# The down projection of a decoder layer with seven half-width block products in place of eight, for 7 of its 11 weight blocks

## The chip, the core and the metric

One core of one Trainium2 chip runs the whole program. The metric is the device time in microseconds from the launch of the program to its end. All times here are of this one core.

## What is computed

One inference step of one decoder layer for 256 prompt tokens and 8 sample tokens (264 together, D_MODEL = 2048, D_FF = 5632). Two token mixers share an input projection; then an output projection, a SwiGLU feed-forward, a gated embedding add and a final norm. The part of the change, cut from the reference:

```python
h = h + mix @ w_out
gu = _rmsnorm(h, g_ffn) @ w_gate_up
h = h + (jax.nn.silu(gu[..., :D_FF]) * gu[..., D_FF:]) @ w_down
e = _rmsnorm(p_l @ w_ple, g_ple)
h = h + jax.nn.sigmoid(h @ w_ple_gate) * e
```

## The kernel before

**Numbers.** Every fp32 operand of a projection is kept as two half-precision parts, high and low. Each weight tile of 128x128 takes three matmuls: high weight with high tokens (L1523), high weight with low tokens (L1525), low weight with high tokens (L1527). The moving side is always the 264 tokens (TOK), kept feature-major, so that a matmul has 264 columns.

**Blocks.** All weights stream through one pipeline. A block is 128 x 1024 fp32 (512 KB). SyncE loads it into one of 4 raw slots; ScalarE writes its high half, scaled, into one of 8 slots of `hi` (`split`, L553) once TensorE has `used` the block that stood there; VectorE writes the low half into `lo` from raw and hi (`split`, L857); TensorE does 24 matmuls with it (`stream`, L1492). A raw slot is free when VectorE's low half is done (`lo_done`). Each engine runs its own instructions strictly in program order. In a group, ScalarE and VectorE are 4 blocks ahead (AHEAD) of the evacuation of the group before.

**Stages.** In order: input projection, output projection, embedding, feed-forward (`S_FFN`, 22 groups of 8 blocks: gate and up columns), down projection (`S_DOWN`, L133: 4 groups of 512 output columns, 22 blocks each), gate (`S_GATE`). A group sums into four banks of `acc`. In the feed-forward stage `evac_ffn` on VectorE multiplies the sigmoid from ScalarE with the two halves and splits the result into `ff_hi` and `ff_lo`. In the down stage `evac_down` adds the four tiles to `h_all` and splits them into `n_hi` and `n_lo` for the gate; `scale_e` scales the embedding e in between. GpSimd only moves DMAs in the early stages and makes eight subtractions of 128x264 at L542.

## Time and profile before

| | us |
|---|---|
| Three runs | 1207.12, 1204.43, 1206.81 |
| Median | 1206.81 |
| Span of the profiled execution | 1203.2 |
| TensorE busy in it | 1187.4 |
| Down projection in it | 237.6 |

The profile is of one execution. Its span reaches from the first to the last instruction; no other time is recorded for that execution, and the median of the runs is 3.6 us above its span. In the names below PE is TensorE, DVE VectorE, ACT ScalarE, POOL GpSimd. A matmul's own duration (0.28 us) is its latency: starts follow each other faster, since matmuls are pipelined.

### The profile page before, as it was taken

The page shows a single profiled execution, that of the slowest core. Times are in us where ns is not written, and L with a number is a line of the kernel's source. Part 1 is how long each engine was busy: PE and PEld are TensorE (multiplying, and loading weights), DVE is VectorE, ACT ScalarE, POOL GpSimd, SP SyncE. Part 2 cuts the span into 40 slices and gives each one's busy share as a digit, 9 for nine tenths or more (in the row PEclk, how much of TensorE's full clock was granted, in tenths as well). Part 3 has the DMA queues.
Part 4 walks back from the last instruction along what each step waited for, and adds up shares of the span by engine and source line. Part 5 has one row for each costly group of instructions (what it writes and reads, how often), then busy time and mean ns, then how long its engine had stood idle before and what let it go on. Part 6 is the DMA issues. An engine that isn't in the chain of part 4 may idle for free.

```text
span 1203.2 us, 27497 instructions
## 1 busy us (share of the span) xinstructions
PE 1187.4 (99%) x10670; PEld 1032.8 (86%) x10670; DVE 795.1 (66%) x1232; ACT 546.6 (45%) x746; POOL 55.5 (5%) x80
## 2 busy tenths in 40 slices
...
GB/s 260 247 215 167 244 215 189 217 177 199 191 188 177 224 211 173 227 159 217 202 167 222 169 204 214 161 215 182 161 238 172 216 174 211 184 206 192 185 157 72
DMA packets 173255, 234.67 MB, mean 195 GB/s; under 512 B 10674, under 2 KB 111257, under 8 KB 172920
## 3 DMA queue, kind: packets, MB, share of 16 engines
...
q8 instruction: 38, 0.62, 0.2%
...
HBM read 226.89 MB, written 7.43 MB: 195 GB/s over the span
## 4 chain that ended last, share of the span: by engine, by line
PE 89%; DVE 6%; ACT 1%; issue 1%; DMA 1%; POOL 0%; ACTq 0%; DVEq 0%; POOLq 0%
PE acc L1523 28%; PE acc L1527 28%; PE acc L1525 28%; DVE lo L857 2%; ACT hi L553 1%; PE wrk L1674 1%; DMA raw<-in_w_out_dram 1%; DVE big L1048 1%; DMA big<-in_g_head_dram 1%; DVE mix L1112 0%; DVE xe L1163 0%; DVE hid L1303 0%; DVE state L1067 0%; POOL big L490 0%; PE wrk L1887 0%
## 5 line engine op out<-in xcount | busy, mean ns | idle before, releaser
L857 DVE SCALAR_TENSOR_TENSOR lo<-raw,hi 128x1024 f16<-128x1024 f32 x414 | 497.0, 1221 | 217.3 <-ACT hi L553 213.7
L1525 PE MATMUL acc<-nrm,hi 128*128 128x264 f16 x2296 | 633.7, 276 | 0.0
L1523 PE MATMUL acc<-nrm,hi 128*128 128x264 f16 x2296 | 633.7, 276 | 0.0
L1527 PE MATMUL acc<-nrm,lo 128*128 128x264 f16 x2296 | 633.7, 276 | 0.0
L553 ACT ACTIVATE hi<-raw 128x1024 f16<-128x1024 f32 x414 | 424.8, 1052 | 346.1 <-DMA raw<-in_w_gate_up_dram 132.8
L1523 PEld LDWEIGHTS acc<-nrm,hi 128*128 128x128 f16 x2296 | 224.9, 98 | 33.1 <-ACT xe L780 0.2
L1527 PEld LDWEIGHTS acc<-nrm,lo 128*128 128x128 f16 x2296 | 225.0, 98 | 32.7
L1525 PEld LDWEIGHTS acc<-nrm,hi 128*128 128x128 f16 x2296 | 225.0, 98 | 32.5
L1523 PE MATMUL acc<-big,hi 128*128 128x264 f16 x720 | 198.7, 276 | 0.0
L1525 PE MATMUL acc<-big,hi 128*128 128x264 f16 x720 | 198.7, 276 | 0.0
L1527 PE MATMUL acc<-big,lo 128*128 128x264 f16 x720 | 198.7, 276 | 0.0
L568 ACT ACTIVATE gate_t<-acc 128x264 f32<-128x264 f32 x76 | 29.7, 391 | 157.8 <-PE acc L1527 157.8
L1339 DVE SCALAR_TENSOR_TENSOR tg<-acc,gate_t 128x264 f32<-128x264 f32 x44 | 19.0, 432 | 104.6 <-ACT gate_t L568 104.6
L1525 PEld LDWEIGHTS acc<-big,hi 128*128 128x128 f16 x720 | 70.5, 98 | 10.7
L1523 PEld LDWEIGHTS acc<-big,hi 128*128 128x128 f16 x720 | 70.4, 98 | 10.6
L1527 PEld LDWEIGHTS acc<-big,lo 128*128 128x128 f16 x720 | 70.5, 98 | 10.6
L1523 PE MATMUL acc<-mix,hi 128*128 128x264 f16 x256 | 70.7, 276 | 2.0 <-DVE hid L1220 2.0
L1527 PE MATMUL acc<-mix,lo 128*128 128x264 f16 x256 | 70.7, 276 | 0.0
L1525 PE MATMUL acc<-mix,hi 128*128 128x264 f16 x256 | 70.7, 276 | 0.0
L1523 PEld LDWEIGHTS acc<-mix,hi 128*128 128x128 f16 x256 | 25.0, 98 | 6.0 <-DVE lo L857 2.2
L660 ACT ACTIVATE a<-big 128x256 f32<-128x256 f32 x28 | 10.3, 417 | 40.3 <-DVE big L1048 40.3
L1527 PEld LDWEIGHTS acc<-mix,lo 128*128 128x128 f16 x256 | 25.0, 98 | 3.7
...
## 6 DMA issues: line engine op xcount, KB each, us to landing
...
raw<-in_w_down_dram SPq DMA_DIRECT2D x88, 512.0 KB, 4.6
raw<-in_w_in_dram SPq DMA_DIRECT2D x80, 512.0 KB, 4.6
raw<-in_w_out_dram SPq DMA_DIRECT2D x32, 512.0 KB, 4.6
raw<-in_w_ple_gate_dram SPq DMA_DIRECT2D x32, 512.0 KB, 4.7
state<-in_state_hgrn_dram POOLq DMA_DIRECT2D x8, 512.0 KB, 6.1
out_new_hgrn_sample_dram<-state POOLq DMA_DIRECT2D x8, 512.0 KB, 5.0
...
```

What stands on the lines that cost most here:

```text
L553: nc.scalar.activation(hi[:, st.hl_slot(j), :], raw[:, st.raw_slot(j), :], ACT.Copy, scale=WSCALE).then_inc(hi_done, 1)
L568: nc.scalar.activation(gate_t[:, n, :], acc[:, n, 0:TOK], ACT.Sigmoid, scale=c).then_inc(gate_ready, 1)
L660: last = nc.scalar.activation(to[:, :, :, a], k[:, a, :, :, a], ACT.Copy)
L857: stt(lo[:, st.hl_slot(j), :], raw[:, st.raw_slot(j), :], WSCALE, hi[:, st.hl_slot(j), :], ALU.mult, ALU.subtract).then_inc(lo_done, 1)
L1048: last = tt(x[:, :, at, own], x[:, :, at, own], f[:, :, at, other, 0:1].to_broadcast(shape), ALU.mult)
L1339: stt(tg32[:, n, :], acc[:, n, 0:TOK], C_FFN, gate_t[:, n, :], ALU.mult, ALU.mult).then_inc(acc_free, 1)
L1523: mm(out, wh, x_hi[:, kt, :], start=first, stop=False)
L1525: mm(out, wh, x_lo[:, kt, :], start=False, stop=False)
L1527: last = mm(out, wl, x_hi[:, kt, :], start=False, stop=final)
L1674: last = mm(out[:, h * P:(h + 1) * P].rearrange("p (a n k) -> p a n k", a=2, k=size), k_pack[:, h, :], right, start=True, stop=True)
```

## The change

The down projection gets a class of its own, `Strassen`, with 8 groups of 256 output columns (2 tiles) and 11 blocks each. A block is now 4 row tiles x 2 column tiles. In each group the blocks 0 to 6 are "fast", 7 to 10 "plain"; they come in the order 7, 0, 1, 8, 2, 3, 9, 4, 5, 6, 10. The tokens are cut in two halves of 132 (HALF_TOK).

For a fast block, the product of a 2x2 arrangement of weight tiles with a 2x2 arrangement of (feature tile, token half) is computed from seven products in place of eight. Four products need sums of weight tiles, four need sums of the right side (`T1` to `T4`). Each product is 3 matmuls of 132 columns for each of two row pairs (`product`, `fast_block`). A plain block has 24 matmuls of 264 columns as before.

- A fast block has two items in `hi` and `lo`: "left", three tiles for each row pair, 768 elements wide, from raw; and "sums", 1024 wide, from one of two fp32 buffers `sums` (in `big` and `xe`).
- The sums: VectorE makes the first two (`first_sums`, one instruction of 512 elements), GpSimd the third (256 elements, from the first) and the fourth (256 elements, from the third). ScalarE's high half of "sums" waits for `sum_done`. Then VectorE makes the low half.
- The right side: after each of the first 14 feed-forward groups GpSimd makes `T1` to `T4` (132 elements each) and their low half (528), ScalarE the high half (`high_t`).
- A group sums the products into three banks, and two sets of banks alternate. `take_p1` on ScalarE copies one product out, `evac_down` on VectorE combines them; it stands six items behind the start of the next group (DOWN_AHEAD).
- The loops of this stage are written out, on every engine.

```diff
@@ -130,8 +130,57 @@
 S_FFN = Stage(S_PLE, DFF // 256, 8, dmas=2)
-S_DOWN = Stage(S_FFN, 4, FT // BLOCK_KT, vstep=24)
...
...
+    def __init__(self, prev, groups, order, n_fast):
+        self.groups, self.order, self.n_fast, self.bpg = groups, order, n_fast, len(order)
+        self.b0, self.v0, self.t_end, self.a_end = prev.b_end, prev.v_end, prev.t_end, prev.a_end
+        self.l0 = list(prev.l_end)
+        self.items = [(g, j, part) for g in range(groups) for j in range(self.bpg)
+                      for part in (("left", "sums") if self.fast(j) else ("plain",))]
+        self.per_group = len(self.items) // groups
+        self.raws = groups * self.bpg
+        self.b_end = self.b0 + len(self.items)
+        self.v_end = self.v0 + len(self.items)
+        self.l_end = [n + self.raws // RAW_SLOTS for n in self.l0]
...
+        return self.items.index((g, j, "sums")) - sum(p != "sums" for _, _, p in self.items[:self.items.index((g, j, "sums"))])
+DOWN_FAST = 7
+FAST_FFN = 2 * DOWN_FAST
+DOWN_AHEAD = 6
+S_DOWN = Strassen(S_FFN, 8, (7, 0, 1, 8, 2, 3, 9, 4, 5, 6, 10), DOWN_FAST)
+S_GATE = Stage(S_DOWN, 4, 8, narrow=True)
...
@@ -449,11 +518,19 @@
-            with sp.Fori(0, S_DOWN.groups) as i:
-                for j in range(S_DOWN.bpg):
-                    load(S_DOWN, i, j, std(w_down)(i, j))
+            for r in range(S_DOWN.raws):
+                g, j = divmod(r, S_DOWN.bpg)
+                if r < RAW_SLOTS:
+                    sp.wait_ge(lo_done, S_FFN.b_end - RAW_SLOTS + r + 1)
+                else:
+                    sp.wait_ge(lo_done, S_DOWN.split_through(r - RAW_SLOTS))
+                k, s = 4 * S_DOWN.order[j], S_DOWN.raw_slot(r)
+                sp.dma_start(raw[:, s, :].rearrange("p (k n) -> p k n", k=4), w_down[:, k:k + 4, g * 256:(g + 1) * 256])\
+                    .then_inc(landed[s], 16)
...
@@ -541,6 +618,43 @@
+            def right_sums(i):
+                pool.wait_ge(acc_free, S_FFN.tile(i, 4))
+                nc.gpsimd.tensor_tensor(t1, r12, r11, ALU.subtract).then_inc(t_chain, 1)
+                nc.gpsimd.tensor_tensor(t3, r12, r22, ALU.add)
+                pool.wait_ge(t_chain, i * 2 + 1)
+                nc.gpsimd.tensor_tensor(t2, t1, r22, ALU.add).then_inc(t_chain, 1)
+                pool.wait_ge(t_chain, i * 2 + 2)
+                nc.gpsimd.tensor_tensor(t4, r21, t2, ALU.subtract).then_inc(t_ready, 1)
+                pool.wait_ge(t_hi, i + 1)
+                fx = slice(3 * HALF_TOK, 7 * HALF_TOK)
+                nc.gpsimd.tensor_tensor(fx_lo[:, bass.ds(i, 1), fx], t32.unsqueeze(1), fx_hi[:, bass.ds(i, 1), fx], ALU.subtract)\
+                    .then_inc(t_done, 1)
+            right_sums(0)
+            with pool.Fori(1, FAST_FFN) as i:
+                pool.wait_ge(t_done, i)
+                right_sums(i)
+            for r in range(S_DOWN.raws):
+                g, j = divmod(r, S_DOWN.bpg)
+                if not S_DOWN.fast(j):
...
+                    pool.wait_ge(lo_done, S_DOWN.b0 + [n for n, it in enumerate(S_DOWN.items) if it[2] == "sums"][c - 2] + 1)
+                pool.wait_ge(landed[s], 16 * S_DOWN.landed(r))
+                w = raw[:, s, :].rearrange("p (a q n) -> p q a n", a=2, q=4)
+                l12, l11 = w[:, 0], w[:, 2]
+                to = sums[c % 2].rearrange("p (q a n) -> p q a n", q=4, a=2)
+                pool.wait_ge(sum_chain, 2 * c + 1)
+                nc.gpsimd.tensor_tensor(to[:, 2], l11, to[:, 0], ALU.subtract).then_inc(sum_chain, 1)
+                pool.wait_ge(sum_chain, 2 * c + 2)
+                nc.gpsimd.tensor_tensor(to[:, 3], l12, to[:, 2], ALU.subtract).then_inc(sum_done, 1)
         @block.scalar
...
@@ -552,6 +666,34 @@
+            def split_down(n):
+                g, j, part = S_DOWN.items[n]
+                r = g * S_DOWN.bpg + j
+                src, dst = raw[:, S_DOWN.raw_slot(r), :], hi[:, S_DOWN.hl_slot(n), :]
+                if part == "sums":
+                    c = S_DOWN.sums_before(g, j)
+                    act.wait_ge(sum_done, c + 1)
+                    src = sums[c % 2]
+                else:
+                    act.wait_ge(landed[S_DOWN.raw_slot(r)], 16 * S_DOWN.landed(r))
+                if part == "left":
+                    src, dst = (x.rearrange("p (a x) -> p a x", a=2)[:, :, 0:3 * P] for x in (src, dst))
+                act.wait_ge(used, S_DOWN.b0 + n - HL_SLOTS + 1)
+                nc.scalar.activation(dst, src, ACT.Copy, scale=WSCALE).then_inc(hi_done, 1)
...
+            def take_p1(g):
+                act.wait_ge(used, S_DOWN.b0 + (g + 1) * S_DOWN.per_group)
+                act.wait_ge(e_rstd if g == 0 else down_sum, max(g, 1))
+                nc.scalar.activation(d32[:, 0:HALF_TOK], down_bank(g, 0)[:, 2 * HALF_TOK:3 * HALF_TOK], ACT.Copy)\
+                    .then_inc(p1_ready, 1)
...
+            def high_t(i):
+                act.wait_ge(t_ready, i + 1)
+                nc.scalar.activation(fx_hi[:, bass.ds(i, 1), 3 * HALF_TOK:7 * HALF_TOK], t32.unsqueeze(1), ACT.Copy).then_inc(t_hi, 1)
...
@@ -790,14 +932,23 @@
             group(S_FFN, 0, lambda: gates(S_FFN, 0, range(2), C_FFN), done=3 + len(FFN_SPLITS), late=1)
-            with act.Fori(1, S_FFN.groups - 1) as i:
+            with act.Fori(1, FAST_FFN + 1) as i:
...
@@ -857,14 +1008,39 @@
+            def first_sums(g, j):
+                r, c = g * S_DOWN.bpg + j, S_DOWN.sums_before(g, j)
+                dve.wait_ge(landed[S_DOWN.raw_slot(r)], 16 * S_DOWN.landed(r))
+                if c >= 2:
+                    dve.wait_ge(lo_done, S_DOWN.b0 + [n for n, it in enumerate(S_DOWN.items) if it[2] == "sums"][c - 2] + 1)
+                w = raw[:, S_DOWN.raw_slot(r), :].rearrange("p (a q n) -> p q a n", a=2, q=4)
+                to = sums[c % 2].rearrange("p (q a n) -> p q a n", q=4, a=2)
+                tt(to[:, 0:2], w[:, 3].unsqueeze(1).to_broadcast([P, 2, 2, P]), w[:, 1:3], ALU.subtract).then_inc(sum_chain, 1)
+            def split_down(n):
+                g, j, part = S_DOWN.items[n]
+                if part == "left":
+                    first_sums(g, j)
+                src, high, low = raw[:, S_DOWN.raw_slot(g * S_DOWN.bpg + j), :], hi[:, S_DOWN.hl_slot(n), :], lo[:, S_DOWN.hl_slot(n), :]
+                if part == "sums":
+                    src = sums[S_DOWN.sums_before(g, j) % 2]
+                if part == "left":
+                    src, high, low = (x.rearrange("p (a x) -> p a x", a=2)[:, :, 0:3 * P] for x in (src, high, low))
+                dve.wait_ge(hi_done, S_DOWN.b0 + n + 1)
+                stt(low, src, WSCALE, high, ALU.mult, ALU.subtract).then_inc(lo_done, 1)
...
@@ -1333,19 +1509,26 @@
+                if fast and not (isinstance(i, int) and i == 0):
+                    dve.wait_ge(t_ready, i)
...
@@ -1371,28 +1558,44 @@
+            def evac_down(g):
+                dve.wait_ge(used, S_DOWN.b0 + (g + 1) * S_DOWN.per_group)
+                ht = HALF_TOK
+                h1, h2, h12 = h_all[:, 2 * g, :], h_all[:, 2 * g + 1, :], h_all[:, 2 * g:2 * g + 2, :].rearrange("p k t -> p (k t)")
+                u2, u4, u3, u5 = a32[:, 0, 0:ht], d32[:, ht:2 * ht], d32[:, 2 * ht:3 * ht], d32[:, 3 * ht:4 * ht]
+                bank0, bank1, bank2 = (down_bank(g, n) for n in range(3))
+                stt(h2, bank1[:, 0:TOK], C_FF, h2, ALU.mult, ALU.add)
+                dve.wait_ge(p1_ready, g + 1)
+                link(tt(u2, d32[:, 0:ht], bank1[:, 2 * ht:3 * ht], ALU.add))
+                link(tt(d32[:, ht:3 * ht].rearrange("p (q t) -> p q t", q=2), u2.unsqueeze(1).to_broadcast([P, 2, ht]),
+                        bank2[:, 0:2 * ht].rearrange("p (q t) -> p q t", q=2), ALU.add))
+                tt(u5, u3, bank2[:, 0:ht], ALU.add)
+                stt(h1, bank0[:, 0:TOK], C_FF, h1, ALU.mult, ALU.add).then_inc(down_free, 1)
+                dve.wait_ge(down_free, g + 1)
+                stt(h12, d32, C_FF, h12, ALU.mult, ALU.add).then_inc(down_sum, 1)
...
+                dve.wait_ge(down_chain, g + 1)
+                stt(nl, h12, HSCALE, nh, ALU.mult, ALU.subtract).then_inc(n_ready, 1)
+            def scale_e(k):
+                tt(e_all[:, k, :], e_all[:, k, :], rstd_bc, ALU.mult).then_inc(e_ready, 1)
+            at = AHEAD
+            for g in range(S_DOWN.groups):
+                upto = (g + 1) * S_DOWN.per_group + DOWN_AHEAD
+                while at < min(upto, len(S_DOWN.items)):
+                    split_down(at)
+                    if at % S_DOWN.per_group in (9, 12):
+                        scale_e(2 * g + (at % S_DOWN.per_group == 12))
+                    at += 1
+                if g == S_DOWN.groups - 1:
+                    for j in range(AHEAD):
+                        split(S_GATE, 0, j)
+                evac_down(g)
...
@@ -1875,8 +2078,62 @@
-            with pe.Fori(0, S_DOWN.groups) as i:
-                stream(S_DOWN, i, ff_hi, ff_lo, ready=lambda j: pe.wait_ge(ff_ready, j + 1))
+            PLACE = {"P2": (0, 0), "P3": (0, 1), "P1": (0, 2), "P4": (1, 0), "P6": (1, 2), "P5": (2, 0), "P7": (2, 1)}
+            def product(g, name, wh, wl, group, right, start, stop):
+                bank, at = PLACE[name]
+                out = down_bank(g, bank)[:, at * HALF_TOK:(at + 1) * HALF_TOK]
+                cols = slice(RIGHT[right] * HALF_TOK, (RIGHT[right] + 1) * HALF_TOK)
+                mm(out, wh, fx_hi[:, group, cols], start=start, stop=False, skip_group_check=True)
+                mm(out, wh, fx_lo[:, group, cols], start=False, stop=False, skip_group_check=True)
+                return mm(out, wl, fx_hi[:, group, cols], start=False, stop=stop, skip_group_check=True)
+            def fast_block(g, j):
+                u = S_DOWN.order[j]
+                for part, products in (("left", (("P2", 0, "R21"), ("P4", P, "T4"), ("P1", 2 * P, "R11"))),
+                                       ("sums", (("P5", 0, "T1"), ("P7", 2 * P, "T3"), ("P6", 4 * P, "T2"), ("P3", 6 * P, "R22")))):
+                    n = S_DOWN.item(g, j, part)
+                    pe.wait_ge(lo_done, S_DOWN.b0 + n + 1)
+                    wh, wl = hi[:, S_DOWN.hl_slot(n), :], lo[:, S_DOWN.hl_slot(n), :]
+                    for a in range(2):
+                        for name, at, right in products:
+                            cols = slice(at + a * (4 * P if part == "left" else P), at + a * (4 * P if part == "left" else P) + P)
+                            last = product(g, name, wh[:, cols], wl[:, cols], 2 * u + a, right,
+                                           start=name == "P5" and a == 0 and j == 1,
+                                           stop=name in ("P1", "P5", "P6", "P7") and a == 1 and j == S_DOWN.bpg - 2)
+                    last.then_inc(used, 1)
...
+                    for kk in range(4):
+                        cols, k = slice(kk * 256 + t * P, kk * 256 + (t + 1) * P), 4 * S_DOWN.order[j] + kk - 2 * FAST_FFN
+                        mm(out, wh[:, cols], ff_hi[:, k, :], start=j == 0 and kk == 0, stop=False, skip_group_check=True)
+                        mm(out, wh[:, cols], ff_lo[:, k, :], start=False, stop=False, skip_group_check=True)
+                        last = mm(out, wl[:, cols], ff_hi[:, k, :], start=False, stop=j == S_DOWN.bpg - 1 and kk == 3, skip_group_check=True)
```

How the engines' orders change in the down projection. On VectorE in the loop of before, around a scaling of e (L1389; the rows of ISA and REGISTER_ALU compute the next wait's value):

```order
L857 SCALAR_TENSOR_TENSOR lo<-raw,hi 128x1024 [waits hi_done]
L856 REGISTER_ALU
L857 SCALAR_TENSOR_TENSOR lo<-raw,hi 128x1024 [waits hi_done]
L1389 ISA
L1389 TENSOR_TENSOR xe<-xe,gate_t 128x264
L856 REGISTER_ALU
L857 SCALAR_TENSOR_TENSOR lo<-raw,hi 128x1024 [waits hi_done]
L1389 ISA
```

On VectorE in a group of after, two fast blocks (L1019 is `first_sums`, L1032 the low half, first of left, then of sums; L1585 is `scale_e`) and a plain one:

```order
L1019 TENSOR_TENSOR big<-raw 128x512 [waits lo_done,landed0]
L1032 SCALAR_TENSOR_TENSOR lo<-raw,hi 128x2x384 [waits hi_done]
L1032 SCALAR_TENSOR_TENSOR lo<-big,hi 128x1024 [waits hi_done]
L1585 TENSOR_TENSOR xe<-xe,gate_t 128x264
L1032 SCALAR_TENSOR_TENSOR lo<-raw,hi 128x1024 [waits hi_done]
L1019 TENSOR_TENSOR xe<-raw 128x512 [waits lo_done,landed2]
L1032 SCALAR_TENSOR_TENSOR lo<-raw,hi 128x2x384 [waits hi_done]
L1032 SCALAR_TENSOR_TENSOR lo<-xe,hi 128x1024 [waits hi_done]
```

Each block had one instruction; a fast one now has three, and the third waits for ScalarE before the next block's first can run. The same stretch on ScalarE (L684, high halves):

```order
L684 ACTIVATE hi<-raw 128x2x384 [waits used,landed2]
L684 ACTIVATE hi<-xe 128x1024 [waits used,sum_done]
L684 ACTIVATE hi<-raw 128x2x384 [waits used,landed3]
L684 ACTIVATE hi<-big 128x1024 [waits used,sum_done]
L684 ACTIVATE hi<-raw 128x1024 [waits used,landed0]
L690 ACTIVATE tg<-ps 128x132 [waits e_rstd,used]
```

The high half of each sums item waits for `sum_done`, which GpSimd sends; before, every row there waited for a landed block and a used slot. GpSimd in the same stage, where it had nothing before:

```order
L654 TENSOR_TENSOR big<-raw,big 128x256 [waits sum_chain,landed1,lo_done]
L656 TENSOR_TENSOR big<-raw,big 128x256 [waits sum_chain]
L654 TENSOR_TENSOR xe<-raw,xe 128x256 [waits sum_chain,landed2,lo_done]
L656 TENSOR_TENSOR xe<-raw,xe 128x256 [waits sum_chain]
L654 TENSOR_TENSOR big<-raw,big 128x256 [waits sum_chain,landed3,lo_done]
```

GpSimd's first difference (L654) waits for VectorE's sums, its second (L656) for its first (both by `sum_chain`).

## Rows read from the trace of the kernel before

**Rows 1.** The page's head: span; busy time, share and count of TensorE
```profile
span 1203.2 us, 27497 instructions
...
PE 1187.4 (99%) x10670; PEld 1032.8 (86%) x10670; DVE 795.1 (66%) x1232; ACT 546.6 (45%) x746; POOL 55.5 (5%) x80
```

**Rows 2.** The page's chain that ended last, by engine
```profile
PE 89%; DVE 6%; ACT 1%; issue 1%; DMA 1%; POOL 0%; ACTq 0%; DVEq 0%; POOLq 0%
```

**Rows 3.** Stretches: feed-forward, down projection, 298 to 305 us, the end
```profile
core 0: us, PE busy (x) PEld busy (x) DVE busy (x) ACT busy (x) POOL busy (x), PEclk, DMA share, GB/s
386.40:862.05 475.65, 475.65 (x4227) 413.62 (x4227) 288.81 (x354) 203.47 (x236) 5.61 (x6) 1.00 0.62 196
862.05:1099.65 237.60, 237.60 (x2113) 206.65 (x2112) 130.46 (x152) 93.46 (x91) 0.00 (x0) 1.00 0.57 195
298.00:305.00 7.00, 5.04 (x46) 4.18 (x44) 6.39 (x13) 2.90 (x3) 0.00 (x0) 1.00 0.31 93
1193.30:1203.20 9.90, 0.87 (x5) 0.27 (x3) 3.38 (x8) 3.33 (x5) 0.00 (x0) 0.50 0.59 218
```

**Rows 4.** Groups by line in the down projection: busy us, mean ns | idle
```profile
L1523 PE MATMUL acc<-big,hi 128*128 128x264 f16 x704 | 194.3, 276 | 0.0
...
L1378 DVE SCALAR_TENSOR_TENSOR hid<-acc,hid 128x264 f32 (+1 forms) x15 | 6.5, 433 | 7.1 <-PE acc L1527 7.1
```

**Rows 5.** Order of time, one block in the down projection: start us, us
```profile
1032.36 1.06 ACT L553 ACTIVATE hi<-raw 128x1024 f16<-128x1024 f32 x1 [1.64 <-PE acc L1527]
...
1033.44 1.23 DVE L857 SCALAR_TENSOR_TENSOR lo<-raw,hi 128x1024 f16<-128x1024 f32 x1 [1.47 <-ACT hi L553]
```

**Rows 6.** Order of time on TensorE: first and last of 32 narrow matmuls, then a wide one
```profile
129.27 0.17 PE L1762 MATMUL wrk<-q,s 128*128 128x2 f16 x1
...
130.05 0.16 PE L1763 MATMUL wrk<-q,mix 128*128 128x1 f16 x1
130.08 0.27 PE L1527 MATMUL acc<-nrm,lo 128*128 128x264 f16 x1
```

**Rows 7.** VectorE's groups by line and shape, whole span
```profile
L1348 DVE TENSOR_TENSOR big<-a,big 128x528 f32 x20 | 14.2, 708 | 3.0
...
L1346 DVE TENSOR_SCALAR big<-a 128x528 f32 x20 | 8.7, 435 | 3.0 <-DVE a L1343 3.0
...
L1163 DVE TENSOR_TENSOR xe<-xe 128x512 f32<-128x512 f32 x6 | 4.2, 692 | 0.2
L1025 DVE SCALAR_TENSOR_TENSOR big<-acc,gate_t 128x128 f32<-128x128 f32 x16 | 3.9, 286 | 2.0 <-ACT gate_t L568 1.4
```

**Rows 8.** Order of time around GpSimd's subtractions (L542), 384 to 397 us
```profile
384.90 0.42 ACT L790 ACTIVATE nrm<-a 128x264 f16<-128x264 f32 x1
...
385.03 0.72 POOL L542 TENSOR_TENSOR nrm<-tg,nrm 128x264 f16<-128x264 f32 x1 [1.94 <-ACT nrm L790]
...
388.16 1.23 DVE L857 SCALAR_TENSOR_TENSOR lo<-raw,hi 128x1024 f16<-128x1024 f32 x1 [1.41 <-ACT hi L553]
...
388.83 1.10 POOL L542 TENSOR_TENSOR nrm<-tg,nrm 128x264 f16<-128x264 f32 x1 [1.94 <-ACT nrm L790]
...
391.29 1.21 DVE L857 SCALAR_TENSOR_TENSOR lo<-raw,hi 128x1024 f16<-128x1024 f32 x1
...
391.58 1.47 POOL L542 TENSOR_TENSOR nrm<-a,nrm 128x264 f16<-128x264 f32 x1 [1.65 <-ACT nrm L790]
...
392.43 0.48 DVE L1326 SCALAR_TENSOR_TENSOR tg<-hid,gf,wrk 128x264 f32<-128x264 f32 x1
...
393.44 0.76 POOL L542 TENSOR_TENSOR nrm<-tg,nrm 128x264 f16<-128x264 f32 x1 [0.39 <-ACT nrm L790]
...
394.34 1.23 DVE L857 SCALAR_TENSOR_TENSOR lo<-raw,hi 128x1024 f16<-128x1024 f32 x1 [0.29 <-ACT hi L553]
...
395.01 1.10 POOL L542 TENSOR_TENSOR nrm<-a,nrm 128x264 f16<-128x264 f32 x1 [0.81 <-ACT nrm L790]
```

**Rows 9.** Order of time on VectorE after two feed-forward groups
```profile
820.40 4.62 DVE L857 SCALAR_TENSOR_TENSOR lo<-raw,hi 128x1024 f16<-128x1024 f32 x4
...
867.94 4.56 DVE L857 SCALAR_TENSOR_TENSOR lo<-raw,hi 128x1024 f16<-128x1024 f32 x4
```

**Rows 10.** The page's DMA issues of the down weights: KB each, us to landing
```profile
raw<-in_w_down_dram SPq DMA_DIRECT2D x88, 512.0 KB, 4.6
```

More of the change, by code:

```diff
@@ L579, in group @@
                 else:
-                    for j in range(min(AHEAD, nxt.bpg)):
-                        split(nxt, 0, j)
+                    for n in range(AHEAD):
+                        split_down(n)
                 evac()
@@ L792, in _ @@
             group(S_FFN, 0, lambda: gates(S_FFN, 0, range(2), C_FFN), done=3 + len(FFN_SPLITS), late=1)
-            with act.Fori(1, S_FFN.groups - 1) as i:
+            with act.Fori(1, FAST_FFN + 1) as i:
+                group(S_FFN, i, lambda: gates(S_FFN, i, range(2), C_FFN), between=lambda: high_t(i - 1))
+            with act.Fori(FAST_FFN + 1, S_FFN.groups - 1) as i:
                 group(S_FFN, i, lambda: gates(S_FFN, i, range(2), C_FFN))
@@ L797, in _ @@
             nc.scalar.activation(rstd_bc, rstd_bc, ACT.Sqrt).then_inc(rstd_ready, 1)
-            with act.Fori(0, S_DOWN.groups - 1) as i:
-                group(S_DOWN, i, lambda: None)
-            group(S_DOWN, S_DOWN.groups - 1, lambda: None, S_GATE)
+            at = AHEAD
[7 more added lines that the diff above has]
+                        split(S_GATE, 0, j)
+                take_p1(g)
             act.wait_ge(e_ready, KT)
@@ L867, in group @@
                         between(n)
+                if nxt is not None:
+                    for n in range(AHEAD):
+                        split_down(n)
                 evac()
@@ new lines, in scale_e @@
+            def scale_e(k):
+                tt(e_all[:, k, :], e_all[:, k, :], rstd_bc, ALU.mult).then_inc(e_ready, 1)
+            at = AHEAD
+            for g in range(S_DOWN.groups):
+                upto = (g + 1) * S_DOWN.per_group + DOWN_AHEAD
+                while at < min(upto, len(S_DOWN.items)):
+                    split_down(at)
+                    if at % S_DOWN.per_group in (9, 12):
+                        scale_e(2 * g + (at % S_DOWN.per_group == 12))
+                    at += 1
+                if g == S_DOWN.groups - 1:
+                    for j in range(AHEAD):
+                        split(S_GATE, 0, j)
+                evac_down(g)
@@ new lines, in plain_block @@
+            def plain_block(g, j):
+                n = S_DOWN.item(g, j, "plain")
+                pe.wait_ge(lo_done, S_DOWN.b0 + n + 1)
+                pe.wait_ge(ff_ready, 2 * S_DOWN.order[j] + 2)
+                wh, wl = hi[:, S_DOWN.hl_slot(n), :], lo[:, S_DOWN.hl_slot(n), :]
+                for t in range(2):
+                    out = down_bank(g, t)[:, 0:TOK]
+                    for kk in range(4):
[3 more added lines that the diff above has]
+                        last = mm(out, wl[:, cols], ff_hi[:, k, :], start=False, stop=j == S_DOWN.bpg - 1 and kk == 3, skip_group_check=True)
+                last.then_inc(used, 1)
```

136 lines of the change are left out of this document (89 added, 47 removed).

## The prediction

> **What bounds the kernel now.** I read the page's head first, then the chain that ended last, then busy time by stage, then one block's life in the down projection. The reader is to see in the head that TensorE is busy for 1187 of the 1203.2 us of the span [rows 1]; in the chain, that 89% of what ended last is TensorE [rows 2]; and by stage, that the down projection is 237.60 us in which TensorE is busy for all 237.60, at granted clock 1.00, with VectorE at 130.46, ScalarE at 93.46 and GpSimd at nothing [rows 3]. Its work is 3 x 704 = 2112 matmuls of 264 columns [rows 4], so one takes 237.60 / 2112 = 112.5 ns. A weight block of 24 matmuls lasts 2.70 us. In it ScalarE needs 1.06 us for the high half, VectorE starts 0.02 us after that and needs 1.23 us for the low half [rows 5]. Both then wait for TensorE: the two splits are well hidden today. What the change is worth is therefore decided by two paces: TensorE's new one, and that of whatever prepares the blocks.
>
> **TensorE's new work.** A fast block (56 of 88, seven in each of eight groups) is seven products of 6 matmuls with 132 columns, 42 in all; a plain block (32) keeps 24 of 264. That is 2352 narrow and 768 wide matmuls. No row has 132 columns in half precision. From below, matmuls of 1 and 2 columns, each with its own 128x128 weight load, start every 25 ns: 32 of them lie between 129.27 and 130.08 us [rows 6]. So reloading weights twice as often does not bound a narrow matmul. From above there is the wide one, 112.5 ns. Its columns take 264 / 2.4 GHz = 110.0 ns and 2.5 ns are left over; with 132 columns that makes 55.0 + 2.5 = 57.5 ns, which I take. TensorE then needs 2352 x 57.5 ns + 768 x 112.5 ns = 135.2 + 86.4 = 221.6 us, or 2.42 us for a fast block: 16.0 us less than today. This would be the whole gain if the blocks came in time.
>
> **What a fast block now costs before TensorE may have it.** The order on the engines shows it. VectorE makes two of the four sums, splits the left part, then stands at the split of the sums; that waits for ScalarE's high half of the sums, which waits for GpSimd's second difference, which waits for its first, which waits for VectorE's two sums. The next block's first sums are queued behind the waiting split, so nothing of the next block's chain can begin. The period of a fast block is thus one trip round the loop. Its parts:
> - First sums, 512 elements on VectorE: 0.69 us by the row of that size [rows 7].
> - Left split on VectorE, 768 elements. Between 264 and 1024 elements VectorE adds 1.04 ns an element (0.43 to 1.23 us), so 1.23 - 256 x 1.04 ns = 0.96 us. Free-running instructions on VectorE start 0.08 us before the end of the one before (391.29 + 1.21 against 392.43), so it runs from 0.61 to 1.57 us.
> - GpSimd's first difference, 256 elements. Nearest are its 264-element instructions: 0.72 and 0.76 us when undisturbed. Three others took 1.10, 1.47 and 1.10 us, and each was under way while VectorE ran a low-half split with two inputs in SBUF. All three ended 0.54 to 0.55 us after that split did (389.39 and 389.93; 392.50 and 393.05; 395.57 and 396.11), however long they had overlapped [rows 8]. I read this as GpSimd being held off its operands until the split is over. The left split is such an instruction and starts ahead of it, so the difference ends at 1.57 + 0.53 = 2.10 us.
> - GpSimd's second difference: VectorE is idle now, so 0.72 us, and a hand-over on its own engine of 0.06 us (my choice between the 0.03 us of VectorE on itself and the 0.08 us from ScalarE to GpSimd at 385.03 [rows 8]): 2.88 us.
> - ScalarE's high half of 1024 elements: hand-over 0.08, then 1.06 us: 4.02 us. Its left part and its plain blocks, at most 1.06 us each, are done beside VectorE's low halves and the next first sums.
> - VectorE's low half of the sums: hand-over 0.03, then 1.23: 5.28 us; the next first sums start 0.08 earlier. **Period 5.20 us against TensorE's 2.42.**
>
> **The sum.** Today TensorE goes from the feed-forward stage into the down projection at 862.06 us. VectorE is then in the evacuation and the row norm of the stage before, and its next split starts at 867.94 [rows 9]: 5.9 us. Four items are split by then, TensorE's work for them is 2.7 + 1.04 + 1.38 + 1.04 = 6.2 us, so that time is covered, but it counts from there for VectorE. Left: one sums split 1.14; 54 fast blocks x 5.20 = 280.8; 31 plain blocks at VectorE's back-to-back pace of (4.62 - 1.22) / 3 = 1.135 us [rows 9], 35.2; seven group evacuations of eight instructions (twice 0.29 for 132 columns, three times 0.43 for 264, 0.71 + 0.43 + 0.71 for 528 [rows 4, 7]), with overlaps and six hand-overs 3.7 us each, 25.9; sixteen scalings of e at 0.34, 5.4; TensorE's last plain block 2.7. Together 5.9 + 1.1 + 280.8 + 35.2 + 25.9 + 5.4 + 2.7 = **357.0 us against 237.6, or 119.4 more.** The eighth evacuation lies beside the gate stage's first blocks.
>
> Edits at nothing: the four GpSimd sums and ScalarE's high half in the first fourteen feed-forward groups. VectorE has 288.81 of 475.65 us busy there [rows 3]. The wait that ScalarE gets stands before its split of block 6. GpSimd is held by VectorE's first splits, those from 820.40 to 825.02 in the group shown [rows 9], of which the last may end some 3 us later, near 828; TensorE, 2.70 us a block, comes to block 6 only near 833. Without that cover it would be up to 3 us in each of thirteen groups, 39 us. Loads: a raw slot is refilled in 4.6 us [rows 10], while three more blocks take at least 7.5 us.
>
> The profiled execution's span is 1203.2 us; the median of the three times is 3.6 above it, which I keep. 1203.2 + 119.4 + 3.6 = 1326.2, I say 1326.
>
> **The rivals.**
> - *GpSimd is not held* by the left split (chance 0.12). Then its first difference ends at 0.77 + 0.72 = 1.49, the period is 4.59 us, and the time 1326 - 54 x 0.61 = 1293. Against it are the three ends in [rows 8]. With 0.6 us for each difference it would be 1280.
> - *The chain is dearer* (0.18). GpSimd's second difference at the longest row, 1.47 us, gives a period of 5.95 and 1367 us. Or the clock falls: TensorE would idle up to 2.7 us in each fast block. A gap of 2.2 us at 301 us left the clock at 1.00, while it stood at 0.50 in the last 9.9 us, where only 0.87 were busy [rows 3]. At half clock all through, TensorE would need 2 x 221.6 = 443 us, 206 more than now: 1412. It would then hardly idle, so I expect at most part of it.
> - *The blocks come in time*, TensorE sets the pace, and the change gains 16.0 us: 1191 (0.03). That is the other side. It decides where the period falls below 5.20 - 119.4 / 54 = 2.99 us. First sums and low half alone are 0.69 + 1.23 - 0.08 = 1.84, so both differences, ScalarE's 1.06 us and all hand-overs would have to pass in 1.15. Only two differences for next to nothing do that. For it speaks only that the four engines' own busy times would fit.
> - *The blocks come in time and narrow matmuls cost more* than their columns (0.05). If each took 81 ns, the stage would last 190.5 + 86.4 = 276.9 us, 39 more than now: 1246. The 25 ns of [rows 6] speak against it. It also needs a period under 3.71 us.
>
> The Trainium skill ("TensorE: Matmul & The Clock Gate", on the back-to-back issue gap) puts a sustained pair of weight load and matmul at about 81 ns for 128 columns. This case's trace has the load hidden down to 25 ns a pair, so I give that rule only the chance above.
>
> **How the numbers follow.** Forecast 0.62, GpSimd not held 0.12, dearer 0.18, narrow matmuls dear 0.05, in time 0.03. The range takes in the forecast, the rival of 1293 and its cheaper variant, and the 1367 us with a part of the clock's loss: 1275 to 1385. Outside lie the two cheap-chain rivals and the far end of the clock's, near 0.15. About 0.2% (2.4 us) is what a measurement of this kernel can tell from no change. Slower by more 0.96, within it 0.01, faster 0.03.
>
> **What would show it.** In the down stage: TensorE busy near 222 of some 357 us; narrow matmuls starting every 57.5 ns; one fast block every 5.2 us; VectorE's largest idle time before the low half of the sums, ended by ScalarE, some 2.5 us each; ScalarE's before its high half of the sums, ended by GpSimd; GpSimd's first difference near 1.3 us and its second near 0.72. I am wrong if GpSimd's first difference ends before the left split does, if its 256-element instruction is far from 0.72 us, or if TensorE's clock leaves 1.00 in this stage.

## The result, and the profile after

The changed kernel takes 1327.36 us (median of 4 runs, 1326.16 to 1330.02) against 1206.2 us for the kernel before in the same comparison: ratio 1.1011, 95% interval [1.0995, 1.1028]. The forecast was 1326 us, in the range 1275 to 1385. The profiled execution took 1330.02 us with a span of 1328.2.

The page's head and its chain, which answer to [rows 1] and [rows 2]:

```profile
span 1328.2 us, 29592 instructions
...
PE 1212.4 (91%) x11678; PEld 1062.2 (80%) x11678; DVE 900.3 (68%) x1360; ACT 595.4 (45%) x824; POOL 227.8 (17%) x262
...
PE 63%; DVE 15%; POOL 8%; ACT 6%; issue 5%; DMA 2%; POOLq 0%; ACTq 0%; SPq 0%; DVEq 0%
```

TensorE's share of the chain fell from 89% to 63%; VectorE, GpSimd, ScalarE and the issue time between them hold a third of it. The stretches say where that is (feed-forward, down projection, gate stage; columns as in [rows 3]):

```profile
386.40:861.86 475.46, 475.46 (x4229) 413.24 (x4227) 302.81 (x356) 211.53 (x251) 70.23 (x80) 1.00 0.63 194
861.86:1219.49 357.63, 261.31 (x3124) 235.97 (x3123) 219.32 (x278) 130.97 (x151) 108.08 (x108) 0.90 0.40 126
1219.49:1328.20 108.71, 95.18 (x830) 81.86 (x827) 77.47 (x135) 44.58 (x57) 0.00 (x0) 0.95 0.50 160
```

The span grew by 125.0 us: the feed-forward stage 475.46 against 475.65 (-0.2), the down projection 357.63 against 237.60 (+120.0, forecast 357.0), the gate stage 108.71 against 1203.20 - 1099.65 = 103.55 (+5.2, for which the forecast had nothing). In the down projection TensorE's busy 261.31 us and its waits make up the whole:

```profile
PE ps L2088 <- DVE lo L1032: 96.3, 63, 2.5
```

63 waits of up to 2.5 us (1.5 in the mean), all for VectorE's low half, at 56 fast blocks. One block's trip round the loop, VectorE, then GpSimd, then ScalarE, each in order of time:

```profile
1006.26 0.68 DVE L1019 TENSOR_TENSOR xe<-raw 128x512 f32<-128x512 f32 x1
1006.87 0.95 DVE L1032 SCALAR_TENSOR_TENSOR lo<-raw,hi 128x768 f16<-128x768 f32 x1
1010.32 1.23 DVE L1032 SCALAR_TENSOR_TENSOR lo<-xe,hi 128x1024 f16<-128x1024 f32 x1 [2.51 <-ACT hi L684]
1011.47 0.69 DVE L1019 TENSOR_TENSOR big<-raw 128x512 f32<-128x512 f32 x1
```
```profile
1007.12 1.28 POOL L654 TENSOR_TENSOR xe<-raw,xe 128x256 f32<-128x256 f32 x1 [7.88 <-DVE xe L1019]
1008.48 0.72 POOL L656 TENSOR_TENSOR xe<-raw,xe 128x256 f32<-128x256 f32 x1
```
```profile
1009.24 1.06 ACT L684 ACTIVATE hi<-xe 128x1024 f16<-128x1024 f32 x1 [7.07 <-POOL xe L656]
```

VectorE's first sums start at 1006.26, the next block's at 1011.47: 5.20 us by the unrounded times, which is the period of the loop. GpSimd's two differences are of one size, and the first takes 1.28 us against 0.72: it starts at 1007.12, inside VectorE's left split (to 1007.82), and ends 0.58 us after it. The means of all 54 say the same:

```profile
L654 POOL TENSOR_TENSOR big<-raw,big 128x256 f32<-128x256 f32 x27 | 34.6, 1283 | 123.1 <-DVE big L1019 123.1
L654 POOL TENSOR_TENSOR xe<-raw,xe 128x256 f32<-128x256 f32 x27 | 34.3, 1271 | 120.0 <-DVE xe L1019 120.0
L656 POOL TENSOR_TENSOR xe<-raw,xe 128x256 f32<-128x256 f32 x27 | 19.6, 725 | 2.1
```

### The profile page after: what moved, and what is told of

The parts are those of the page before. It is cut to its first block, busy times and chain, and to the rows that moved or that the text cites. A ratio compares the mean times of both kernels' runs of the same rounds, so it can differ in the third digit from the quotient of the medians.

```text
span 1328.2 us, 29592 instructions
## 1 busy us (share of the span) xinstructions
PE 1212.4 (91%) x11678; PEld 1062.2 (80%) x11678; DVE 900.3 (68%) x1360; ACT 595.4 (45%) x824; POOL 227.8 (17%) x262
## 4 chain that ended last, share of the span: by engine, by line
PE 63%; DVE 15%; POOL 8%; ACT 6%; issue 5%; DMA 2%; POOLq 0%; ACTq 0%; SPq 0%; DVEq 0%
PE ps L1726 20%; PE ps L1730 20%; PE ps L1728 20%; DVE lo L1032 5%; ACT hi L684 4%; POOL big L654 3%; POOL xe L654 3%; DVE lo L1008 2%; POOL big L656 1%; POOL xe L656 1%; DVE big L1019 1%; DVE xe L1019 1%; DMA raw<-in_w_ple_gate_dram 1%; DMA raw<-in_w_in_dram 1%; ACT hi L667 1%
## 5 line engine op out<-in xcount | busy, mean ns | idle before, releaser
L1726 PE MATMUL ps<-nrm,hi 128*128 128x264 f16 x2296 | 634.8, 276 | 4.2 <-ACT gate_t L710 3.4
L1728 PE MATMUL ps<-nrm,hi 128*128 128x264 f16 x2296 | 634.8, 276 | 0.0
L1730 PE MATMUL ps<-nrm,lo 128*128 128x264 f16 x2296 | 634.8, 276 | 0.0
L1008 DVE SCALAR_TENSOR_TENSOR lo<-raw,hi 128x1024 f16<-128x1024 f32 x326 | 401.7, 1255 | 128.7 <-ACT hi L667 125.0
L667 ACT ACTIVATE hi<-raw 128x1024 f16<-128x1024 f32 x326 | 334.8, 1052 | 181.3 <-DMA raw<-in_w_gate_up_dram 105.2
L1726 PEld LDWEIGHTS ps<-nrm,hi 128*128 128x128 f16 x2296 | 225.0, 98 | 38.2 <-ACT gate_t L710 3.6
L1730 PEld LDWEIGHTS ps<-nrm,lo 128*128 128x128 f16 x2296 | 225.2, 98 | 33.0
L1728 PEld LDWEIGHTS ps<-nrm,hi 128*128 128x128 f16 x2296 | 225.2, 98 | 32.8
L2088 PE MATMUL ps<-big,hi 128*128 128x132 f16 x784 | 162.7, 241 | 96.3 <-DVE lo L1032 96.3
L2089 PE MATMUL ps<-late,hi 128*128 128x132 f16 x784 | 162.2, 240 | 0.0
L2090 PE MATMUL ps<-big,lo 128*128 128x132 f16 x784 | 162.0, 240 | 0.0
L1032 DVE SCALAR_TENSOR_TENSOR lo<-raw,hi 128x768 f16<-128x768 f32 (+1 forms) x88 | 92.2, 1054 | 1.3 <-ACT hi L684 1.3
L654 POOL TENSOR_TENSOR big<-raw,big 128x256 f32<-128x256 f32 x28 | 35.4, 1263 | 278.8 <-DVE big L1019 278.8
L1032 DVE SCALAR_TENSOR_TENSOR lo<-big,hi 128x1024 f16<-128x1024 f32 x28 | 34.3, 1225 | 69.5 <-ACT hi L684 69.5
L1032 DVE SCALAR_TENSOR_TENSOR lo<-xe,hi 128x1024 f16<-128x1024 f32 x28 | 34.2, 1223 | 67.8 <-ACT hi L684 67.8
L684 ACT ACTIVATE hi<-raw 128x768 f16<-128x768 f32 (+1 forms) x88 | 77.5, 905 | 5.1 <-DMA raw<-in_w_down_dram 5.1
L684 ACT ACTIVATE hi<-xe 128x1024 f16<-128x1024 f32 x28 | 29.6, 1056 | 111.8 <-POOL xe L656 111.8
```

The costliest lines, as they stand in the source:

```text
L654: nc.gpsimd.tensor_tensor(to[:, 2], l11, to[:, 0], ALU.subtract).then_inc(sum_chain, 1)
L667: nc.scalar.activation(hi[:, st.hl_slot(j), :], raw[:, st.raw_slot(j), :], ACT.Copy, scale=WSCALE).then_inc(hi_done, 1)
L684: nc.scalar.activation(dst, src, ACT.Copy, scale=WSCALE).then_inc(hi_done, 1)
L1008: stt(lo[:, st.hl_slot(j), :], raw[:, st.raw_slot(j), :], WSCALE, hi[:, st.hl_slot(j), :], ALU.mult, ALU.subtract).then_inc(lo_done, 1)
L1032: stt(low, src, WSCALE, high, ALU.mult, ALU.subtract).then_inc(lo_done, 1)
L1726: mm(out, wh, x_hi[:, kt, :], start=first, stop=False)
```

## The experiments

All times are medians (of two runs in experiments 1 to 4, four in 5 to 7, ten in 8); each ratio, with its 95% interval, is against the kernel before on the same chip (1205.3 us for the first four, 1205.43 us for the others). In the edits, `-` is the changed kernel and `...` stands for what is left out.

**1. The left split ahead of the first sums.** Does GpSimd's first difference wait for VectorE's split?

```diff
-                if part == "left":
-                    first_sums(g, j)
...
                 stt(low, src, WSCALE, high, ALU.mult, ALU.subtract).then_inc(lo_done, 1)
+                if part == "left":
+                    first_sums(g, j)
```

> Only VectorE's order changes: the left split now stands ahead of the first sums, so nothing of VectorE runs beside GpSimd's first difference. Theory (GpSimd is held off by the left split): the first difference (L654 before) falls from 1.28 to 0.72 us like the second, but the left split's 0.87 us now lies in the loop. Period 0.87 + 0.68 + 0.17 + 0.72 + 0.08 + 0.72 + 0.03 + 1.06 + 0.03 + 1.15 = 5.51 us against 5.20, total about 1344 us. Rival (the first difference is slow by its own shape or operands): it stays at 1.28, period 6.07, total about 1374 us.

1345.12 us, ratio 1.116 [1.1128, 1.1193]. GpSimd's pair, now with nothing of VectorE's beside it:

```profile
1004.46 0.73 POOL L654 TENSOR_TENSOR big<-raw,big 128x256 f32<-128x256 f32 x1 [3.98 <-DVE big L1019]
1005.27 0.73 POOL L656 TENSOR_TENSOR big<-raw,big 128x256 f32<-128x256 f32 x1
```

The first difference fell from 1.28 to 0.73 us, so those 0.55 us were time behind the split. The kernel is slower all the same, because the split now stands in the loop by itself, with 0.87 us (its 0.95 less the 0.08 by which the next instruction overlaps it). The period is 5.51 us, as expected; that is 54 x 0.31 = 17 us more, and 17.8 were measured.

**2. No weight sums.** The four sums are left out, and the second item of a fast block is split from raw as it lies, so the products that need sums get wrong weights; every matmul and split stays.

```diff
-                if part == "sums":
-                    c = S_DOWN.sums_before(g, j)
-                    act.wait_ge(sum_done, c + 1)
-                    src = sums[c % 2]
-                else:
-                    act.wait_ge(landed[S_DOWN.raw_slot(r)], 16 * S_DOWN.landed(r))
+                act.wait_ge(landed[S_DOWN.raw_slot(r)], 16 * S_DOWN.landed(r))
...
```

> Leaves out all four weight sums: the sums items are split from the raw block itself, so the output is not the down projection. TensorE's instructions are those of the changed kernel. Theory (the preparation loop sets the pace, a narrow matmul costs 57.5 ns): VectorE needs 2.0 us for a fast block, TensorE 2.42, so the stage falls from 357.6 to about 222 us and the total to about 1191 us, clock 1.00. Rival (narrow matmuls cost about 81 ns each and were hidden by the loop): stage 277 us, total about 1246 us.

1192.55 us, ratio 0.9894 [0.9866, 0.9923]. Its down projection and gate stage:

```profile
864.80:1087.66 222.86, 222.08 (x3122) 210.59 (x3120) 188.93 (x225) 139.82 (x153) 0.00 (x0) 1.00 0.68 211
1087.66:1191.20 103.54, 93.33 (x830) 81.13 (x827) 75.11 (x133) 42.47 (x55) 0.00 (x0) 0.96 0.47 149
```

and some narrow matmuls in order of time:

```profile
1000.04 0.22 PE L2063 MATMUL ps<-big,hi 128*128 128x132 f16 x1
1000.10 0.22 PE L2064 MATMUL ps<-late,hi 128*128 128x132 f16 x1
1000.16 0.22 PE L2065 MATMUL ps<-big,lo 128*128 128x132 f16 x1
1000.22 0.22 PE L2063 MATMUL ps<-big,hi 128*128 128x132 f16 x1
1000.27 0.22 PE L2064 MATMUL ps<-late,hi 128*128 128x132 f16 x1
1000.33 0.22 PE L2065 MATMUL ps<-big,lo 128*128 128x132 f16 x1
```

One starts every 57.5 ns, as forecast, and TensorE's work for the stage is 222.1 us (forecast 221.6). The seven products do save their 15 us (222.86 against 237.60); what costs 135 us more is the forming of the sums. The whole gains only 12.8 us, because this run enters the stage 2.8 us later (864.80 against 862.05): TensorE's clock fell once near 305 us, long before the changed stage (last section). The Trainium skill ("TensorE: Matmul & The Clock Gate", on the back-to-back issue gap) has about 81 ns for a sustained pair of weight load and matmul of 128 columns; here the measurement decides, at 57.5 ns for 132 columns with a new weight tile each.

**3. All four sums on VectorE.** GpSimd's loop over the sums goes; the hand-overs to GpSimd and back go, and VectorE gets 0.85 us more work in a block.

```diff
                 tt(to[:, 0:2], w[:, 3].unsqueeze(1).to_broadcast([P, 2, 2, P]), w[:, 1:3], ALU.subtract).then_inc(sum_chain, 1)
+                dve.wait_ge(sum_chain, 2 * c + 1)
+                tt(to[:, 2], w[:, 2], to[:, 0], ALU.subtract).then_inc(sum_chain, 1)
+                dve.wait_ge(sum_chain, 2 * c + 2)
+                tt(to[:, 3], w[:, 0], to[:, 2], ALU.subtract).then_inc(sum_done, 1)
...
```

> The third and fourth sums move from GpSimd to VectorE, behind the first two. Theory (the trip over GpSimd is in the loop): two instructions of 0.42 us and two hand-overs of 0.03 replace 1.28 + 0.72 + 0.28 us, and the left split lies beside ScalarE's high half: period 1.59 + 0.03 + 1.06 + 0.03 + 1.15 = 3.86 us against 5.20, total about 1327 - 54 x 1.34 = 1255 us. Rival (VectorE's own work is what counts): 0.9 us more for each of 54 blocks, total about 1376 us.

1256.57 us, ratio 1.0426 [1.0383, 1.0468], against 1255 expected. Moving work onto the busiest of the helpers took 71 us off the changed kernel. The stage, and two groups of VectorE's instructions in it:

```profile
863.70:1149.15 285.45, 240.94 (x3125) 217.24 (x3124) 265.18 (x386) 131.02 (x151) 0.00 (x0) 0.97 0.51 158
```
```profile
L1020 DVE SCALAR_TENSOR_TENSOR lo<-xe,hi 128x1024 f16<-128x1024 f32 x28 | 34.2, 1223 | 6.9 <-ACT hi L668 6.9
...
L1007 DVE TENSOR_TENSOR xe<-raw,xe 128x256 f32<-128x256 f32 x27 | 11.5, 425 | 0.9
```

The idle time ahead of the sums' low half fell from 67.8 to 6.9 us for each of the two buffers: VectorE hardly waits any more and is busy for 265 of 285 us. Two group evacuations lie 35.93 us apart (976.41 and 1012.34) against 45.29 in the changed kernel, 1.34 us less for each of seven fast blocks: a period of 3.86 us, as expected. A difference takes it 0.425 us against GpSimd's 0.725.

**4. First sums one item ahead.** GpSimd keeps its two differences, but VectorE no longer queues the next block's sums behind the split that waits; the first sums get a semaphore of their own.

```diff
-                if part == "left":
+                if n == 1:
                     first_sums(g, j)
+                if n + 1 < len(S_DOWN.items) and S_DOWN.items[n + 1][2] == "left" and n > 0:
+                    first_sums(*S_DOWN.items[n + 1][:2])
...
```

> VectorE makes the first sums of the next fast block one item earlier, ahead of the low half on which it waits, so that two blocks' chains overlap; GpSimd's differences stay. Theory with the hold (GpSimd moves only while VectorE waits, some 1.1 us of operand time a block besides VectorE's 2.63): period about 4.0 us, 3.7 to 4.4, total about 1262 us. Without the hold: VectorE's 2.63 us or TensorE's 2.42 us would set the pace, total 1190 to 1200 us. If the queue order were not the cause at all: no change, 1327 us.

1265.55 us, ratio 1.05 [1.0461, 1.054], against 1262 expected. So half of the loss was that queue order. The evacuations lie 37.03 us apart, so that the mean period is 4.02 us, inside the 3.7 to 4.4 expected if the two engines hold each other off, and far from the 2.63 expected if they do not. Much of the other half shows where both engines now work at once, VectorE first, then GpSimd:

```profile
999.69 1.21 DVE L1034 SCALAR_TENSOR_TENSOR lo<-big,hi 128x1024 f16<-128x1024 f32 x1
1000.82 1.48 DVE L1034 SCALAR_TENSOR_TENSOR lo<-raw,hi 128x768 f16<-128x768 f32 x1
```
```profile
999.93 1.55 POOL L654 TENSOR_TENSOR xe<-raw,xe 128x256 f32<-128x256 f32 x1 [1.93 <-DVE xe L1019]
1001.56 1.32 POOL L656 TENSOR_TENSOR xe<-raw,xe 128x256 f32<-128x256 f32 x1
```

They take turns: VectorE ends at 1000.90, GpSimd 0.58 us later at 1001.48, VectorE 0.82 us later at 1002.30, GpSimd 0.58 us later at 1002.88. The left split, 0.95 us alone, takes 1.48. Over the stage its mean is 1332 ns, VectorE's first sums take 839 ns in place of 684, and GpSimd's four groups have means from 1295 to 1336. The Trainium skill ("SBUF — State Buffer", the section on SBUF's two separate sides) calls the pair of ports that the two engines share an exclusive lock, which the engine that starts first holds for its whole instruction; the alternation, in which each ends 0.58 or 0.82 us after the other, agrees.

**5. The gate's sigmoids ahead of two late splits.** On the 5.2 us of the gate stage (below).

```diff
-            group(S_GATE, 0, lambda: gates(S_GATE, 0, range(TPG), C_H))
+            group(S_GATE, 0, lambda: gates(S_GATE, 0, range(TPG), C_H), late=2)
```

> The changed kernel with one edit in the gate stage: ScalarE issues the gate's sigmoids of group 0 ahead of the splits of the last two of gate group 1's four weight blocks, instead of behind all four. Theory (the late landing of those blocks holds the sigmoid back, and the sigmoid holds TensorE): the 3.63 us wait of TensorE at 1240.98 goes, and with it the 3.4 us of matmuls at half clock behind it, which cost some 1.7 us; the gate stage falls from 108.7 us to about 103.6 us and the time from 1327 to about 1322 us. Rival (the late landing stops TensorE whatever the order, since gate group 1's matmuls want those same blocks): the wait moves to the matmuls of these blocks and the time stays at 1327 us, within 1 us.

`late=2` lets ScalarE issue the sigmoids ahead of the last two of the four splits that stood before them. 1330.48 us, ratio 1.1036 [1.1018, 1.1055]: no gain, and neither the 1322 nor the 1327 us that were expected; the interval overlaps that of the changed kernel. The waits of TensorE from 1215 us to the end, in the changed kernel and then here:

```profile
PE ps L1726 <- ACT gate_t L710: 3.4, 1, 3.4
```
```profile
PE ps L2144 <- DVE big L1639: 1.8, 1, 1.8
PE ps L1726 <- DVE lo L1008: 1.4, 1, 1.4
...
PE ps L1726 <- ACT gate_t L710: 0.2, 1, 0.2
```

The wait for the sigmoid fell from 3.4 to 0.2 us; others of 1.4 and 1.8 us came later in the stage, and it lasts 107.7 us in place of 108.7. The theory was right on the wait and wrong on its worth.

**6 to 8. Four or five fast blocks of eleven, sums one item ahead.** Spread between plain blocks. In 6 and 8 VectorE makes all four sums as in experiment 3; in 7 GpSimd keeps the last two as in experiment 4.

```diff
-DOWN_FAST = 7
-S_DOWN = Strassen(S_FFN, 8, (7, 0, 1, 8, 2, 3, 9, 4, 5, 6, 10), DOWN_FAST)
+DOWN_FAST = 4
+S_DOWN = Strassen(S_FFN, 8, (4, 0, 5, 6, 1, 7, 2, 8, 9, 3, 10), DOWN_FAST)
...
```

For experiment 8 the lines are `DOWN_FAST = 5` and `(5, 0, 6, 1, 7, 2, 8, 3, 9, 4, 10)`.

> Four of the eleven weight blocks of a group in seven products instead of seven of eleven, in the order fast, plain, fast, plain and so on, with all four weight sums on VectorE and formed one item ahead of their use. Theory (the serial loop of VectorE and GpSimd was the bound; where it fits beside TensorE the saved matmul time is gained): TensorE has 4 x 2.42 + 7 x 2.70 = 28.6 us for a group and 228.5 us for the stage, 9 us under the kernel before; VectorE has 4 x 3.52 + 7 x 1.135 + 3.63 + 0.69 = 26.4 us for a group, which is less; the time is about 1197 us, against 1205 before. Rival (blocks of both kinds cannot be had in time even so, because the operands of a fast block form a chain of 4.6 us through VectorE, ScalarE and VectorE again): 1206 to 1225 us, with waits of TensorE at the fast blocks.

> As the kernel with four fast blocks, but the third and fourth sums stay on GpSimd, also formed one item ahead. Theory (GpSimd's use of its operands and VectorE's two-operand work exclude each other, so the work of both adds up): VectorE 4 x 2.63 + 7 x 1.135 + 3.63 + 0.69 = 22.8 us and GpSimd's 4 x 1.1 us of sums on top gives 27.1 us for a group, under TensorE's 28.6 us: about 1197 us, the same as with all sums on VectorE. Rival (the later hand-over through GpSimd keeps the operands late, as in the changed kernel): 1205 to 1225 us.

> Five of eleven blocks fast, all sums on VectorE, one item ahead. Theory: TensorE has 5 x 2.42 + 6 x 2.70 = 28.3 us for a group (226.2 us for the stage), VectorE 5 x 3.52 + 6 x 1.135 + 4.3 = 28.7 us: VectorE is the bound again by a little, 229.8 us for the stage, about 1198 to 1200 us, that is no better than four blocks. If the count of saved columns alone decided, it would be 1194 us; if VectorE's operand work is dearer in this mix, 1205 us or more.

| | time us | ratio [95%] | down stage us | TensorE busy | VectorE busy |
|---|---|---|---|---|---|
| 6, four, VectorE | 1198.01 | 0.9948 [0.993, 0.9966] | 230.5 | 229.4 | 208.6 |
| 7, four, with GpSimd | 1212.38 | 1.0059 [1.0043, 1.0076] | 241.9 | 234.2 | 202.9 |
| 8, five, VectorE | 1204.40 | 0.9989 [0.9979, 0.9998] | 235.9 | 229.7 | 224.7 |

Down projection and gate stage of experiment 6:

```profile
861.53:1092.04 230.51, 229.40 (x2693) 209.12 (x2692) 208.60 (x294) 118.03 (x128) 0.00 (x0) 1.00 0.63 197
1092.04:1195.80 103.76, 93.48 (x830) 81.14 (x827) 76.88 (x135) 43.97 (x56) 0.00 (x0) 0.96 0.50 159
```

Experiment 6 beats both kernels, 7.4 us under the one before, with a ratio whose interval lies clear of 1, and 1 us from its expected 1197. Experiment 7 differs from it only in who makes two differences, and is 14.4 us slower. Its groups in the down projection, VectorE, then GpSimd:

```profile
L1034 DVE SCALAR_TENSOR_TENSOR lo<-raw,hi 128x768 f16<-128x768 f32 x31 | 46.0, 1482 | 0.0
...
L1034 DVE SCALAR_TENSOR_TENSOR lo<-big,hi 128x1024 f16<-128x1024 f32 x15 | 18.4, 1226 | 25.6 <-ACT hi L684 25.6
L1587 DVE TENSOR_TENSOR xe<-xe,gate_t 128x264 f32<-128x264 f32 x16 | 11.0, 689 | 0.0
```
```profile
L654 POOL TENSOR_TENSOR big<-raw,big 128x256 f32<-128x256 f32 x15 | 23.2, 1550 | 69.3 <-DVE big L1019 69.3
```

Here the theory that the busy times would fit (27.1 us for a group under TensorE's 28.6) fell, and the rival held. VectorE is even idle, waiting for ScalarE, for 25.6 us ahead of one buffer's low halves and 8.4 ahead of the other's; two differences of 1.5 and 1.3 us deliver the sums late although no engine is full. Experiment 8 came out 4 to 6 us above its expected 1198 to 1200. VectorE is busy for 224.7 of 235.9 us, with its instructions at their usual times (the left split 950 ns), and waits 4.5 us for loads, which the expectation had at nothing. TensorE waits 6.2 us for it, in seven places, and its busy time is 3.5 us over the expected 226.2, part of it in one spell at half clock.

## Why the prediction was right, and where it was not

- **TensorE's work** (57.5 ns, 2.42 us a fast block, 221.6 us): shown by experiment 2, 57.5 ns and 222.1 us. The busy time of the changed kernel is 261.3, most of the difference for the clock's sake (below).
- **The loop and its parts**: period 5.20 us, as forecast. First sums 0.68 (0.69), left split 0.95 (0.96), GpSimd's differences 1.28 and 0.72, ScalarE 1.06, low half 1.23. That it is a serial loop, and not too much work for any engine, is shown by experiment 3, which adds VectorE's work and gains 71 us, and by experiment 4, which only lets VectorE start the next block's sums before it waits, and gains 62.
- **GpSimd held off by the left split**: experiment 1, 1.28 to 0.73 us. The forecast named only GpSimd as held; experiments 4 and 7 show VectorE held just as much (0.95 to 1.48 us), which did not matter in the changed kernel, since there VectorE is idle while GpSimd works.
- **Seven evacuations** at 3.7 us: the one from 1002.63 to 1006.26 took 3.63. The other terms of the sum were within half a microsecond too: the start 6.3 us (5.9), the 54 fast blocks 281.1 (280.8), the plain blocks 35.2, the scalings 5.5 (5.4), the end 3.1 (2.7), as TensorE still had the last sums item to do. The errors have both signs, and 0.6 us is left of them. **Feed-forward edits at nothing**: 475.46 against 475.65 us.
- **The clock: missed.** The forecast said 1.00 in the down projection, and that it would be wrong if the clock left it. It stood at 0.50 in 16 spells, 0.90 in the mean. One of them, in stretches of 1 us:

```profile
1031.00:1032.00 1.00, 1.00 (x12) 1.00 (x10) 0.00 (x0) 0.12 (x1) 0.76 (x2) 0.50 0.84 297
1032.00:1033.00 1.00, 1.00 (x11) 0.86 (x8) 0.04 (x1) 1.00 (x2) 0.00 (x0) 0.50 0.00 0
1033.00:1034.00 1.00, 0.13 (x2) 0.00 (x0) 1.00 (x1) 1.00 (x2) 0.00 (x0) 0.86 0.00 0
```

  TensorE works through its block at 1.2 GHz and is still done at 1033.1, ahead of VectorE's low half. Busy time rises by 261.3 - 222.1 = 39 us and waiting falls by as much. By the starts of the matmuls some 28 of the 39 us lie in the spells. Most of the rest is no work at all: before a wait the last matmul counts as busy to the end of its latency (experiment 4 has 238.8 us of the same matmuls at 0.99). The spells cost the path nothing. They fall on different blocks in each group, and still the evacuations start every 45.29 us:

```profile
957.33 0.42 DVE L1568 SCALAR_TENSOR_TENSOR hid<-ps,hid 128x264 f32<-128x264 f32 x1
1002.63 0.42 DVE L1568 SCALAR_TENSOR_TENSOR hid<-ps,hid 128x264 f32<-128x264 f32 x1
1047.92 0.42 DVE L1568 SCALAR_TENSOR_TENSOR hid<-ps,hid 128x264 f32<-128x264 f32 x1
```

  and VectorE waits for ScalarE in this stage, never for TensorE:

```profile
DVE lo L1032 <- ACT hi L684: 135.5, 54, 2.5
DVE tg L1053 <- ACT gate_t L941: 0.5, 1, 0.5
```

  As a rival ("the clock falls", up to 1412 us) it happened in part and had no price, because TensorE was not the bound.
- **The gate stage: missed**, 5.2 us. The forecast laid the eighth evacuation beside its first blocks and gave the stage nothing. What the trace shows is ScalarE around 1241 us:

```profile
1239.85 1.06 ACT L667 ACTIVATE hi<-raw 128x1024 f16<-128x1024 f32 x1 [0.23 <-DMA raw<-in_w_ple_gate_dram]
1241.80 1.06 ACT L667 ACTIVATE hi<-raw 128x1024 f16<-128x1024 f32 x1 [0.89 <-DMA raw<-in_w_ple_gate_dram]
1242.87 1.28 ACT L710 ACT_TABLE_LOAD   x1
1244.16 1.24 ACT L710 ACTIVATE gate_t<-ps 128x264 f32<-128x264 f32 x4
```

  The gate's sigmoids stand behind splits that wait for loads, and TensorE waits 3.4 us for them; at half clock behind that wait it loses about 1.7 us more. The same place in the kernel before:

```profile
1114.57 1.28 ACT L568 ACT_TABLE_LOAD   x1
1119.43 0.39 ACT L568 ACTIVATE gate_t<-acc 128x264 f32<-128x264 f32 x1 [3.58 <-PE acc L1527]
```

  There the sigmoid waits for TensorE, with 3.58 us to spare. Experiment 5 took this wait away and the stage still lasted 107.7 us, so it is not the root. Over all kernels the length of the gate stage goes with what bounds the stage ahead of it: 103.5, 103.5 and 103.8 us where that is TensorE (before, experiments 2 and 6), 105.3 to 108.7 where the operands are late (the changed kernel, experiments 1, 3, 4, 5, 7, 8). Likely the raw slots, and with them the gate's loads, then come free only as fast as VectorE splits; that was read from the traces and not tried by itself.
- **The offset**: 3.6 us between span and median was kept, but the profiled run has 1.8. Against the profiled run the sum missed the gate stage's 5.2 and the down projection's 0.6, and had the feed-forward stage's 0.2 and 1.8 here too much: 1326.2 + 5.2 + 0.6 - 0.2 - 1.8 = 1330.0. That run is the slowest of the four, 2.7 us above their median. So the loop's 357 us were worked out, but that 1326 lies within 1.4 us of the median of 1327.36 is partly luck: a term of 5.2 us was missing, and the offset and the spread of the runs hid most of it.

Of the rivals, "GpSimd is not held" is excluded by experiment 1, "narrow matmuls cost more" by experiment 2, and "the blocks come in time" by the result; where they do come in time (experiment 2) it gives 1192.55 us, against the 1191 of that rival. Of "the chain is dearer" the longer second difference is excluded by its mean of 725 ns, and the clock is told above.
